# Two transformer layers on eight cores: the casts of the expert weights spread over more stages, and two tables loaded behind the tokens

### What is the reference?

```python
for l in range(DEPTH):
    sx = _modulation(c, ada_w[l], ada_b[l])
    hx = _adaln(x, mix_norm_g[l], sx[0], sx[1])
    cols_x = hx @ w_in[l]
    k_x, v_x = _mla_keys_values(..., rope)
    ...                                   # attention over 2048 + 256 keys, convolution, 2-D DFT
    x = x + sx[2] * mix_x
    x = x + sx[5] * _channel_mixer(_adaln(x, ...), l, ...)

def _moe_swiglu(h, router_w, wg, wu, wd):
    logits = (t @ router_w).astype(jnp.float32)
    top_v, top_i = lax.top_k(logits, TOP_K)
    ...
    for e in range(N_EXPERTS):
        out = out + gates[:, e:e + 1] * _swiglu(t, wg[e], wu[e], wd[e])
```

### What does the change do?

The 48 casts are issued at other places. Layer 0: one in each of three projection blocks, one before the DFT, one behind the first output projection, 13 in the attention (every 20 iterations), 8 in the feed-forward: 26. Layer 1: four in the projections, two in the convolution, one before the DFT, one behind the first output projection, 14 in the attention (every 17 iterations): 22, and none is left behind the attention. The position table `rope` and the DFT table `d256` leave the group of constants, which is waited for as a whole, and are loaded behind the first eight tiles of `x`, each with a semaphore of its own.

```diff
--- before.py
+++ after.py
@@ -455,8 +455,6 @@
     P.dma("sp", vecs[:, :], vecs_d, cconst)
     P.dma("sp", identf[:, :], identf_d, cconst)
     P.dma("sp", cb[:, :], cb_d, cconst)
-    P.dma("sp", rope[:, :], rope_d, cconst)
-    P.dma("sp", d256[:, :, :], d256_d.rearrange("(i p) c -> p i c", p=128), cconst)
     identb = lambda a=128, b=128: cb[0:a, 0:b]
     ones = lambda a=128, b=128: cb[0:a, 128:128 + b]
     permv = cb[0:96, 256:352]
@@ -940,6 +938,8 @@
                 for half in range(2):
                     x_half(n, half, (2 * n + half) % 8, xin[n % 4], half * 512)
             P.release(*xin)
+            P.dma("sp", rope[:, :], rope_d, P.chan("rope"))
+            P.dma("sp", d256[:, :, :], d256_d.rearrange("(i p) c -> p i c", p=128), P.chan("d256"))
             late = [(n, half) for n in range(8, 18) for half in range(2)]
             xlq = []
 
@@ -1071,7 +1071,7 @@
         for f in mk_adaln(0):
             f()
         for si in range(len(streams)):
-            if l == 1 and 1 <= si <= 3:
+            if l == 1 and si <= 3:
                 cast()
             nxt = mk_adaln(si + 1) if si + 1 < len(streams) else []
             if l == 0 and si + 2 < len(streams):
@@ -1091,6 +1091,8 @@
                 f()
                 if ui == 6:
                     ada_rest()
+                    if l == 0 and 1 <= si <= 3:
+                        cast()
                 want = min(len(nxt), len(nxt) * (ui + 1) // (len(un) - 2))
                 while done < want:
                     nxt[done]()
@@ -1155,6 +1157,8 @@
             if k >= 1:
                 conv_b(cjobs[k - 1][1], cjobs[k - 1][2], cjobs[k - 1][3], k - 1)
             ada_rest()
+            if l == 1 and k in (0, 2):
+                cast()
         P.release(dg, ypx, ypc)
         while adk0[0] < 16 and l == 0:
             ada_rest()
@@ -1379,8 +1384,9 @@
         pend = {}
         small = []
         perh = len(its) // NH
-        cstep = (len(its) - 36) // 18
-        cat = set(range(3, 3 + 18 * cstep, cstep))
+        ncast = 14 if last else 13
+        cstep = (len(its) - 40) // ncast
+        cat = set(range(3, 3 + ncast * cstep, cstep))
         for t in range(len(its) + LA):
             if t in cat:
                 cast()
@@ -1553,7 +1559,7 @@
                     if jobn >= 1 and bi in (1, 3):
                         ada_next()
                     if jobn <= 3 and bi == 1:
-                        cast(2 if jobn <= 1 else 1)
+                        cast(2)
                 if jobn == len(groups) - 2:
                     P.release(wr[jobn % 2])
                     w_in_next[0] = w_in_load(1)
```

### What does the profiler show before the change?

How to read it: one execution, slowest core, us unless ns; L and a number is a source line. 1 busy time by engine, 2 the same in 40 slices (tenths; PEclk the granted TensorE clock), 3 DMA queues, 4 the chain that set the end, 5 groups by cost and what they waited for, 6 DMA issues and landing times.

```text
span 3946.8 us, 59616 instructions; the slowest of 8 cores (3892.9 to 3946.8 us)
## 1 busy us (share of the span) xinstructions
PE 3351.2 (85%) x20843; PEld 1920.0 (49%) x20843; DVE 1639.9 (42%) x3102; ACT 1437.4 (36%) x2214; POOL 455.5 (12%) x466
## 2 busy tenths in 40 slices
PE   4787888882699999768888886379999999999998
PEld 2343333331245554223333333257777777777776
DVE  1444777762244445443777754212222222222222
ACT  2544687871421111543588854011111111111111
POOL 0000101101001000000101013221111111111111
PEclk9898999996799999889999987689999999999999
DMA  7233699999939451701599999721664445344211
GB/s 156 62 49 71 73 109 97 101 109 150 187 58 132 82 88 35 96 11 47 59 109 110 111 123 189 211 68 23 203 209 151 146 148 188 108 129 171 55 28 22
DMA packets 218481, 421.95 MB, mean 107 GB/s; under 512 B 32240, under 2 KB 152432, under 8 KB 210928
## 3 DMA queue, kind: packets, MB, share of 16 engines
q0 software_dynamic: 187584, 347.16, 52.7%
q1 hardware_dynamic: 30608, 70.98, 6.2%
HBM read 833.89 MB, written 192.73 MB: 260 GB/s over the span
## 4 chain that ended last, share of the span: by engine, by line
PE 67%; DVE 9%; ACT 8%; issue 6%; another core or an unknown queue 5%; DMA 3%; POOL 0%; DVEq 0%; ACTq 0%; SPq 0%; POOLq 0%
PE psall L244 67%; ACT pt L271 2%; DVE rec L309 2%; DMA out<-xrow 2%; DMA xin<-x 1%; ACT L271 1%; DVE t L298 1%; DVE tmp L298 1%; DVE oe L305 1%; DVE xT L298 1%; ACT sq L271 1%; ACT sqq L271 1%; ACT hb L271 1%; DVE kf L305 1%
## 5 line engine op out<-in xcount | busy, mean ns | idle before, releaser
L244 PE MATMUL psall<-hTt,wb 128*128 128x256 bf16 x8096 | 912.4, 273 | 84.9 <-DMA wb<-wsc,wix 39.0
L244 PEld LDWEIGHTS psall<-hTt,wb 128*128 128x128 bf16 x8096 | 792.8, 98 | 207.9 <-issue 89.8
L275 DVE TENSOR_TENSOR aT<-sg,psall 128x256 bf16<-128x256 f32 x506 | 213.2, 421 | 1096.7 <-PE psall L244 988.8
L271 ACT ACTIVATE pt<-psall,rk 128x1024 bf16<-128x1024 f32 (+1 forms) x592 | 619.5, 1092 | 124.5 <-PE psall L244 122.6
L271 ACT ACTIVATE sg<-psall 128x256 f32<-128x256 f32 (+1 forms) x524 | 204.7, 391 | 1067.4 <-PE psall L244 993.4
L244 PE MATMUL psall<-wb,aT 128*128 128x512 bf16 x2024 | 459.2, 379 | 0.0
L244 PE MATMUL psall<-hT,wr 128*128 128x512 bf16 (+1 forms) x1760 | 353.5, 361 | 97.0 <-DMA wr<-ffn_w_down 91.6
L244 PE MATMUL psall<-pt,va 128*128 128x512 bf16 x1168 | 363.1, 389 | 51.2 <-DVE oe L305 50.6
L244 PE MATMUL psall<-qf,kf 96*128 96x512 bf16 x1168 | 358.1, 387 | 16.4 <-ACT pt L271 11.9
L244 PEld LDWEIGHTS psall<-hT,wr 128*128 128x128 bf16 x1760 | 172.5, 98 | 269.1 <-issue 105.3
L244 PEld LDWEIGHTS psall<-wb,aT 128*128 128x128 bf16 x2024 | 198.0, 98 | 209.6
(11 more groups left out here) (237 smaller groups left out, 3037.9 us busy)
## 6 DMA issues: line engine op xcount, KB each, us to landing
wsc<-moe_w_gate POOLq DMA_DIRECT2D x40, 1024.0 KB, 71.3
wsc<-moe_w_up POOLq DMA_DIRECT2D x40, 1024.0 KB, 80.2
wsc<-moe_w_down POOLq DMA_DIRECT2D x40, 1024.0 KB, 90.0
wb<-wsc SPq DMA_DIRECT2D x5, 3072.0 KB, 33.7
adab<-ada_w POOLq DMA_DIRECT2D x24, 512.0 KB, 6.9
adab<-ada_w POOLq DMA_DIRECT2D x8, 1536.0 KB, 12.5
hs<-zt SPq DMA_DIRECT2D x23, 520.0 KB, 27.6
hld<-hs SPq DMA_DIRECT2D x23, 520.0 KB
```

The costliest lines, as they stand in the source:

```text
L244: return s.op("pe", lambda: nc.tensor.matmul(out.ap, lhsT=lhsT.ap, rhs=rhs.ap, start=start, stop=stop), reads=[lhsT, rhs], writes=[out])
L271: return s.op("act", lambda: nc.scalar.activation(out=out.ap, in_=in_.ap, func=func, **kw), reads=rd, writes=wr)
L275: return s.op(eng, lambda: e.tensor_tensor(out=out.ap, in0=a.ap, in1=b.ap, op=op), reads=[a, b], writes=[out])
```

### What were the times without the change?

| | before |
|---|---|
| median (lowest to highest) | 3950.11 us (3942.51 to 4266.55) |
| profiled execution, its own time | 3947.81 us |
| span of the slowest core, span of the fastest | 3946.8 us, 3892.9 us |
| busy TensorE, VectorE, ScalarE, GpSimd | 85%, 42%, 36%, 12% |
| share of the DMA engines' time, GpSimd's queue | 52.7% |
| share of the DMA engines' time, hardware queue | 6.2% |
| mean granted clock, slowest core | 0.935 |

### Faster or slower?

The edit saved 2.8% of the run time.

The changed kernel takes 0.9722 of the time before (95% interval 0.9694 to 0.9751). Its median over all executions is 3879.84 us, of four executions two took 3835.96 and 3837.84 us; in the other two the cores of one die ran at a lower granted clock, and the ratio leaves those out. The profiled execution took 3837.84 us.

A forecast was written before the change was run, and what follows sets the result against it. Two stages were taken to wait for the cast queue, not an engine. Gains of about 75, 70 and 5 us minus about 20 lost gave net 130, less a little for what freed stages meet next: 3828 us, between 3785 and 3885.

The forecast's parts named there:

- an unnamed piece of the chain, 77.98 us: Between router and experts: a chain piece with no named releaser, taken for the rest of the cast queue, since a gather waits for all casts.
- The rate of the queue: Attention: a cast lands in about 29 us; issued every 21 us the queue grows by about 130 us over 18 casts.
- First term: Start of layer 0's feed-forward: of TensorE's 91.6 us wait for first weights about 75 go; zeroing stores still share the engines.
- Second term: Between router and experts: about 70 of the 224 us from 2369 to 2593 go; routing, preloads and one-hot matmuls stay.
- Third term: Kernel start: about 5 us gained by loading x ahead of the tables.
- The term that was mis-sized: Where DMA engines were nearly idle: small modulation, DFT and attention weight loads queue behind moved casts, about 20 us lost.
- strongest way to the other side: Layer 0's projections and layer 1: moved casts hold up modulation and attention weights six times 25 us; 3950 us, no faster.

### Why was the prediction right?

**The main cause.** In the kernel before more casts stood in GpSimd's program in front of two later stages than the DMA engines could finish by then: 19 in front of layer 0's first feed-forward weights (91.6 us of TensorE's time on the slowest core) and 20 in front of layer 1's first gather (79.4 us of GpSimd's). The change leaves 14 and 15 there, and they are done before those loads are due. With layer 0's placement changed alone, the first wait disappeared and the second stayed; with layer 1's alone, the second disappeared and the first stayed (84.5 us). The stage in front of the feed-forward went from 127.7 to 49.0 us, the one in front of the gather from 109.9 to 42.0 us (mean of cores 4 to 7): together 146.6 us, of which about 122 are left in the end on these cores and 110.0 us in the span of the slowest core. The forecast of 3828 us, between 3785 and 3885, was near: 3835.96 and 3837.84 us were measured.

**That an unnamed piece of the chain, 77.98 us, was the cast queue** was an inference from the program; it held. In the kernel before the last cast landed at about 2535.5 us on the slowest core and the gather went out at 2536.9 us. With the casts of layer 1 placed anew and nothing else, GpSimd's unnamed wait there was gone, and its wait for the indices, 15.3 us, was what remained.

**The rate of the queue: right price, wrong picture.** The forecast took 29 us per cast from three 1 MB transfers at 108 GB/s; 18 casts in a row took 28.0 us each in the kernel before, and 8 took 26.7 us each in the changed one. It set this against one cast every 21 us before and every 26 to 31 us after, as the iterations of the attention would space them. That step did not hold. GpSimd, to which the attention gives nothing to wait for, issued the casts up to six at a time within 15 us and then stood, for 145.7 to 162.2 us in the kernel before and for 39.1 and 154.4 us in the changed one. What decided was the number of casts in front of the next load, 19 against 14, and not the distance between them. The forecast came out all the same because a wider distance over the same attention means fewer casts; in that it was lucky. No run kept the number and changed only the distance; the times of the issues alone show this.

**First term: 75 us of the 91.6.** It was 78.7 us on cores 4 to 7. The reason given for the remainder, that the weights would still share the engines with zeroing stores, was wrong in its effect: no wait remained. The stores do still follow the weights, since GpSimd zeroes their source right behind them: on core 3 the weights go out at 840.8 us instead of 935.1 and the stores start at 847.1 instead of 938.7. But both are through before TensorE comes to the first product at 943.4 us (DMA share 0.01 from 900 to 920 us). With the stores put off in the kernel before, the wait fell from a mean of 82.3 to 60.4 us: so some 22 us of the wait came from the stores colliding with the weights, and the rest from the casts in front of them.

**Second term: 70 us between router and experts.** The stage before the gather lost 67.9 us on cores 4 to 7. On cores 0 to 3 behind the gather 13.2 us came back (mean 1397.4 to 1410.6 us), against 1.9 us on cores 4 to 7. The one-hot product, which had been done during the wait, now stands behind the gather; it took 15 to 17 us on every core before and does so still on cores 4 to 7, but 56 to 60 us on cores 0 to 3, for a reason that stays open.

**Third term: 5 us at the start.** Loading the tables behind the tokens is worth 6.7 to 6.9 us: between the changed kernel and the one with layer 0's placement alone, and between the changed kernel with five casts moved and the kernel before, up to layer 0's output projection. On core 3 the last token tile arrives 10.5 us earlier (transposed at 49.4 instead of 59.9 us).

**The term that was mis-sized: 20 us for loads held up.** The direction and the place were right, the size was about half. With the five casts of layer 0's projections and of both DFTs moved to the feed-forward, the changed kernel lost 37.2 us on cores 4 to 7: 28.4 in layer 0 and 9.2 in layer 1, less 0.4 elsewhere. A modulation load behind a cast landed in up to 25.4 us instead of 6.9, and the DFT tables, which go by the hardware queue, took 20.8 and 21.3 us (median, core 1) instead of 5.4 and 7.0. The chain holds 25.53 and 24.80 us of the first and 23.97 us of the second. The forecast's strongest way to the other side was this mechanism at 25 us a time; it took place about two times in layer 0's projections and once at each DFT, not six times. In layer 1's time before and after the change (836.7 and 836.6 us up to its last output projection) this loss does not show: the DFT grew from 41.0 to 51.1 us, while the attention and the output projection behind it, whose token stores now land in 2.6 us instead of 14.9, fell from 496.6 to 487.3 us together (mean of cores 4 to 7). For that gain the forecast had no term.

The Trainium skill, "DMA: Bandwidth & Descriptors", section "SWDGE vs HWDGE vs iDMA", says that a DMA that changes the type can only be issued by GpSimd, whose path has a single queue, and that transfers of other engines take turns with it on the same 16 DMA engines. The traces agree with the single queue and with the turns: modulation loads wait behind a cast in GpSimd's queue (25.4 us), and DFT loads of SyncE are slowed but not stopped (20.8 against 5.4 us). Who can issue a cast, no run here tries.

**The clock** is no cause of its own. TensorE's mean granted clock rose from 0.935 on the slowest core to 0.947, and in 920 to 980 us from 0.50, the lower level of 1.2 GHz, where the engine stood idle, to 0.83. The feed-forward itself, though, took 581.0 us before and 582.2 us after.

### What carries over to other kernels?

Background transfers that share a queue with weights have a price each: count those that stand in the program in front of the next stage's first load, multiply by the time that one takes (19 times 28.0 us before), and move so many elsewhere that the queue is empty where that load is issued. Spacing them out over a loop is not enough where the issuing engine waits for nothing in the loop: here it issued six casts within 15 us. Put them into stages whose loads are large and far ahead (eight casts instead of six in the feed-forward made it 1.2 us longer), and not into stages that stream small weights just in time (four casts in layer 0's projections and DFT cost 28.4 us). A store moved in program order alone is not moved where nothing makes its engine wait: with the zeroing stores put four pieces later in the program, the first still went out at 929.7 us, and only with a dependence at 1405.4 us.

### What did the runs show of the hardware that was not expected?

On cores 0 to 3 VectorE stood 19.6 to 42.1 us in the one-hot product of the changed kernel, with no releaser that the profile names; on cores 4 to 7 not once. Core 1, VectorE's waits from 2390 to 2480 us:

```profile
DVE ohs L284 <- remote: 42.1, 3, 23.8
```

Core 3 of the kernel before has such waits too, two engines of it, at the experts' first products (45.6 us on VectorE, 47.8 us on ScalarE). The first experts' product starts 65.7 us behind the gather on cores 0 to 3 and 22.8 us on cores 4 to 7, which is most of the difference between the dies (3836.8 us for the slowest core, 3793.1 us at most on cores 4 to 7). What holds these instructions was not tried and stays open.

In two runs TensorE of cores 2 and 3 had a granted clock of 0.81 and 0.82 from 1060 to 1180 us, near the start of the feed-forward, where it was at work nearly without a gap; a piece of 95.55 us took 115.48 us. It is not the gapless work alone: core 1 of the run with five casts moved was as busy there (119.59 of 120 us, core 3 119.64) at a clock of 1.00. Nor is it the new placement in layer 0 alone, which both runs have: the changed kernel's profiled execution has it too and did not show it in the same stretch (1.00). What brings it about stays open.
